# Global attention in a hybrid block: scores formed a second time with keys on partitions, maxima subtracted by the product, no transposes of probabilities

## The diff under test

Scores are formed twice. `scores_a` is now for the maxima alone, with one product a half (the keys' high part). DVE puts the negative maxima in columns of `TOPS` (`maximum_a`); once a group PE turns these columns into rows (`maxima_a`), and ACT copies the two rows of 256 queries into rows 64 and 96 of `QM`, whose rows 0 to 63 hold the high part of the group's queries (`maxima_rows`, `queries_kept`). A second product has keys on partitions (`keyed_a`): a tile of 128 keys is stationary, the 512 queries of the group move; its second half multiplies the keys' low part by `QM`, and ones in key rows 64 and 96 add the negative maximum to each query's column. ACT takes the exponential of the 128x512 result straight into the buffer that the value product reads (`keyed_out`). No probability is transposed.

The row sums, which came with the exponential, are now formed over partitions: POOL adds a group's first seven tiles (`sum_a`), DVE adds the eighth (`total_a`), PE turns the result (`total_a`), DVE reduces it (`gates_a`). The value products of a group stand in one run after its eight keyed products (`value_a`). The events that SP and others wait for at the end are changed, and the last group's totals and gates stand between the first tiles of the next stage.

The heart of the diff; line numbers of the profile of before are those of the lines with a minus.

```diff
-        PB = [sb([128, T], F, W0 + (64 + 4 * i) * KB) for i in range(2)]
+        QM = sb([128, 512], R, W0 + 64 * KB)
+        PSUMS = [sb([128, 512], F, W0 + (66 + 2 * i) * KB) for i in range(2)]
+        PTOTAL = sb([128, 512], F, W0 + 70 * KB)
+        TOPS = sb([128, 144], F, RS + 4352)
...
+        KEYS_TURNED = {g: g + 1 for g in range(NT - 1)}
+        QUERIES_TURNED = {4: 0, 5: 1, 7: 2, 8: 3, 9: 4, 10: 5, 11: 6, 12: 7}
+        VECTORS_TURNED = 13
...
             def scores_a(n):
-                    for x in range(2):
-                        m = e.matmul(ps[half], QT[:, h, tile128(i)], KTS[kv][:, x, half512(half)], start=x == 0, stop=x == 1)
+                    m = e.matmul(ps[half], QT[:, h, tile128(i)], KTS[kv][:, 0, half512(half)], start=True, stop=True)
...
-            def turn_a(n):
-                w.wait_ge(*prob[n])
-                for half in range(2):
-                    ps = bank_at(("t", n, half), 4 + half, ((prob_hi, prob_lo)[half], (n, half)))
-                    for k in range(4):
-                        m = e.transpose(ps[:, tile128(k)], PB[n % 2][:, half512(half)][:, tile128(k)], ident)
...
+            def maxima_a(g):
+                ps = bank_at(("top", g), 7, (top_row, (g, 1)))
+                w.wait_ge(*top[4 * g + 3])
+                for j in range(2):
+                    m = e.transpose(ps[:, tile128(j)], TOPS[:, 16 * j:16 * j + 128], ident)
...
+            def keyed_a(g, k):
+                kv, h, i = A_ITEMS[4 * g]
+                ps = bank_at(("keyed", g, k), 5 - k % 2, (prob, (g, k)))
+                e.matmul(ps, KTS[kv][:, 0, tile128(k)], QT[:, h:h + 2, 128 * i:128 * i + 256], start=True, stop=False)
+                w.wait_ge(*query_a[g])
+                w.wait_ge(*top_row[g, 1])
+                m = e.matmul(ps, KTS[kv][:, 1, tile128(k)], QM[:, :], start=False, stop=True)
...
+            for g in range(A_GROUPS):
+                later = 4 * g + 4 if g + 1 < A_GROUPS else None
+                maxima_a(g)
+                if later:
+                    scores_a(later)
+                    scores_a(later + 1)
+                for k in range(NT):
+                    keyed_a(g, k)
...
+                    if k == 2 and later:
+                        scores_a(later + 2)
+                    if k == 3 and g in QUERIES_TURNED:
+                        turn_head_queries(1, QUERIES_TURNED[g], (7,))
+                    if k == 5:
+                        if later:
+                            scores_a(later + 3)
+                        if g:
+                            total_a(g - 1, 7)
+                value_a(g)
+                if g:
+                    gates_a(g - 1, 4)
...
+            def keyed_out(g, k):
+                w.wait_ge(*keyed_mm[g, k])
...
+                e.activation(a_kept(g, k), psum(("keyed", g, k)), ACT.Exp).then_inc(prob.sem, prob.up((g, k)))
...
+            def total_a(g):
+                w.wait_ge(*prob_sum[g, "last"])
...
+                e.tensor_tensor(PTOTAL[:, :], PSUMS[g % 2][:, :], a_kept(g, NT - 1), ALU.add).then_inc(attn_v.sem, attn_v.up((g, "total")))
...
+            def sum_a(g):
...
+                for k in range(1, NT - 1):
+                    w.wait_ge(*prob[g, k])
+                    if k > 1:
+                        w.wait_ge(*prob_sum[g, k - 1])
+                    e.tensor_tensor(to[:, :], to[:, :] if k > 1 else a_kept(g, 0), a_kept(g, k), ALU.add).then_inc(prob_sum.sem, prob_sum.up((g, k)))
```

More of the change, by code:

```diff
@@ L806, in value_a @@
[L806 to L812, removed]
+            def maxima_a(g):
+                ps = bank_at(("top", g), 7, (top_row, (g, 1)))
+                w.wait_ge(*zero_p["tops"])
+                w.wait_ge(*top[4 * g + 3])
+                for j in range(2):
+                    m = e.transpose(ps[:, tile128(j)], TOPS[:, 16 * j:16 * j + 128], ident)
+                m.then_inc(top_tr.sem, top_tr.up(g))
@@ new lines, in total_a, with value_a @@
+            def total_a(g, b):
+                ps = bank_at(("total", g), b, (attn_v, (g, "sums")))
+                w.wait_ge(*attn_v[g, "total"])
+                for x in range(4):
+                    m = e.transpose(ps[:, tile128(x)], PTOTAL[:, tile128(x)], ident)
+                m.then_inc(total_tr.sem, total_tr.up(g))
+            def value_a(g):
+                kv = A_ITEMS[4 * g][0]
+                if g < 2:
+                    ob = bank_at(("ot", g), 6, (attn_v, (A_GROUPS - 2, "out")), (attn_v, (A_GROUPS - 1, "out"))) if g == 0 else banks[6]
+                else:
+                    ob = banks[6]
+                    w.wait_ge(*attn_v[g - 2, "out"])
+                where["ot", g] = 6
+                o = slice(256 * (g % 2), 256 * (g % 2) + 256)
@@ L823, in pe_program @@
[L823 to L846, removed]
@@ L1536, in act_program, with gates_turned, maxima_rows @@
                     wt.leave()
+            def gates_turned(g):
+                w.wait_ge(*value_mm[g, "gates"])
+                if g:
+                    w.wait_ge(*attn_v[g - 1, "out"])
+                e.activation(GTA[:, :], psum(("gates", g))[:, 0:256], ACT.Copy).then_inc(value_t.sem, value_t.up(g))
+            def maxima_rows(g):
+                w.wait_ge(*top_tr[g])
+                for s in range(2):
+                    r = 64 + 32 * s
+                    e.activation(QM[r:r + 1, 256 * s:256 * s + 256], psum(("top", g))[r:r + 1, 0:256], ACT.Copy).then_inc(
+                        top_row.sem, top_row.up((g, s)))
@@ L1543, in act_program @@
+            queries_kept(0)
             w.wait_ge(*w_hi[5, 3])
             w.wait_ge(*w_lo[5, 3])
[L1545 to L1577, removed]
```

274 lines of the change are left out of this document (193 added, 81 removed).

## The program it belongs to

```
def _gqa_blocked(q, k, v):          # q [1,1024,8,64]; k, v [1,1024,2,64]
    scale = d ** -0.5
    def block(qi):                  # 128 queries at a time
        sc = einsum('bqkgd,bskd->bkgqs', qi, k).astype(float32) * scale
        p = softmax(sc, axis=-1)
        return einsum('bkgqs,bskd->bqkgd', p, v)
o_a = _gqa_blocked(q_a, k_a, v_a) * silu(g_a)
```

## The kernel as it stood

| | us |
|---|---|
| median of 3 runs | 1789.8 (1787.21 to 1790.25) |
| the profiled execution | 1789.95 |
| its span, first to last instruction | 1787.0 |
| PE busy | 1750.1, 98% of the span |
| DVE busy | 944.7, 53% |
| ACT busy | 829.7, 46% |
| POOL busy | 403.0, 23% |
| the stage of the change | 136.5 to 346.7 |

### Its profile

The page is one execution under the profiler, slowest core; times in us unless marked ns, Lnnn a source line. Parts: engine busy times, 40 slices in busy tenths (PEclk is TensorE's granted clock), DMA queues, the critical chain, the costliest instruction groups (busy, mean ns, idle before and its releaser), DMA issues.

```text
span 1787.0 us, 38566 instructions
## 1 busy us (share of the span) xinstructions
PE 1750.1 (98%) x16237; PEld 1402.6 (78%) x16237; DVE 944.7 (53%) x1992; ACT 829.7 (46%) x1822; POOL 403.0 (23%) x395
## 2 busy tenths in 40 slices
PE   9999999999999999999999999999999999999998
PEld 8997776788888688977777777777777876668887
DVE  5667766424433617116556656556545267765513
ACT  5346666425434615225535535535533356655421
POOL 5650000011112433123223122122223201002221
PEclk9999999999999999999999999999999999999999
DMA  5144320143343152333222122122223310006432
GB/s 199 36 156 120 81 63 1 65 124 107 92 122 104 51 200 91 93 110 98 67 73 78 55 73 78 55 74 87 73 63 104 113 56 13 1 1 214 165 128 95
DMA packets 146004, 159.89 MB, mean 89 GB/s; under 512 B 15092, under 2 KB 123960, under 8 KB 145832
## 3 DMA queue, kind: packets, MB, share of 16 engines
q1 hardware_dynamic: 145800, 157.37, 27.8%
q0 software_dynamic: 32, 0.07, 0.0%
HBM read 110.53 MB, written 52.62 MB: 91 GB/s over the span
## 4 chain that ended last, share of the span: by engine, by line
PE 88%; ACT 4%; DVE 4%; DMA 1%; issue 1%; POOL 1%; SPq 0%; DVEq 0%; POOLq 0%; ACTq 0%
PE ps L1005 8%; PE ps L701 7%; PE ps L703 7%; PE ps L702 7%; PE ps L1007 7%; PE ps L1006 7%; PE ps L1123 4%; PE ps L816 4%; PE ps L795 3%; PE ps L895 3%; PE ps L897 3%; PE ps L896 3%; PE ps L803 3%; PE ps L1311 3%; PE ps L1334 2%; PE ps L1321 2%
## 5 line engine op out<-in xcount | busy, mean ns | idle before, releaser
L2858 POOL TENSOR_TENSOR t<-t,t 128x512 fp32r<-128x512 f32 x183 | 240.6, 1328 | 869.4 <-ACT t L1438 822.4
L1005 PE MATMUL ps<-t,t 128*128 128x512 f32 (+2 forms) x720 | 291.1, 404 | 1.7 <-POOL t L2858 1.5
L701 PE MATMUL ps<-t,t 128*128 128x256 f32 (+2 forms) x872 | 281.9, 323 | 1.9 <-ACT t L1445 1.0
L703 PE MATMUL ps<-t,t 128*128 128x256 f32 (+2 forms) x872 | 276.5, 317 | 0.0
L702 PE MATMUL ps<-t,t 128*128 128x256 f32 (+2 forms) x872 | 276.4, 317 | 0.0
L1007 PE MATMUL ps<-t,t 128*128 128x512 f32 (+2 forms) x720 | 268.0, 372 | 0.0
L1006 PE MATMUL ps<-t,t 128*128 128x512 f32 (+2 forms) x720 | 267.7, 372 | 0.0
L701 PEld LDWEIGHTS ps<-t,t 128*128 128x128 f32 x872 | 165.8, 190 | 15.5 <-issue 4.2
L702 PEld LDWEIGHTS ps<-t,t 128*128 128x128 f32 x872 | 166.0, 190 | 10.3 <-issue 0.4
L703 PEld LDWEIGHTS ps<-t,t 128*128 128x128 f32 x872 | 165.8, 190 | 10.4
L1005 PEld LDWEIGHTS ps<-t,t 128*128 128x128 f32 x720 | 135.5, 188 | 37.5 <-issue 14.1
(11 more groups left out here) (270 smaller groups left out, 3183.4 us busy)
## 6 DMA issues: line engine op xcount, KB each, us to landing
t<-in_w_in SPq DMA_DIRECT2D x53, 512.0 KB, 5.9
zgate_spill<-t SPq DMA_DIRECT2D x20, 512.0 KB, 3.0
tile_bias<-t SPq DMA_DIRECT2D x16, 576.0 KB
t<-tile_bias SPq DMA_DIRECT2D x8, 1152.0 KB, 5.9
t<-zgate_spill SPq DMA_DIRECT2D x16, 512.0 KB, 3.9
feat_spill<-t SPq DMA_DIRECT2D x13, 512.0 KB, 3.2
tile_bias<-band_bias SPq DMA_DIRECT2D x48, 128.0 KB
t<-values_and_gates SPq DMA_DIRECT2D x96, 64.0 KB
```

The lines of the kernel that those rows point to most:

```text
L701: e.matmul(dst, lh, rh, start=k == 0, stop=False)
L703: m = e.matmul(dst, ll, rh, start=False, stop=k == n - 1)
L1005: e.matmul(dst, lh, rh, start=k == 0, stop=False)
L2858: e.tensor_tensor(WLO[wslot(b)][:, o], WST[:, o], WHI[wslot(b)][:, o].bitcast(F), ALU.subtract).then_inc(w_lo.sem, w_lo.up((b, p)))
```

## A guess before measuring

PE's issue time was taken to bound the stage (PE 98% busy over the span). -30.4 - 4.05 + 12.3 + 1.6 + 6.4 = -14.15 us from 1789.95 gave 1775.8, so 1776; forecast 1771 to 1781, range 1766 to 1788.

## Measured

Faster: a run takes 0.91% less time than it did.

The changed kernel takes 1772.65 us (median, 1771.33 to 1774.73), the kernel before 1788.97 on the same chip: a ratio of 0.9909, 95% interval 0.9893 to 0.9925. So 12 to 16 us less; 14 had been forecast, and a time of 1771 to 1781.

A forecast was written before the change was run, and what follows sets the result against it.

The forecast's parts named there:

- PE's issue: PE's products and transposes in the changed stage: 1.9 us less a group, 30.4 us less over 16 groups.
- the collision: DVE's sum held up by POOL's addition, delaying the next maxima: 0.8 us in 8 of 16 groups, +6.4 us.
- The exchange: Keyed products waiting for ACT's exponentials over two banks: 0.3 to 1.2 us a group, +12.3 us in all.
- the rows of maxima: First keyed product's second half waiting for ACT's two one-row copies of the maxima: 0.1 a group, +1.6 us.
- The old idle: PE's idle time in the old stage, expected to go with the old waits: -4.05 us.
- No collision: Rival: DVE gets its sum in before POOL in the stage; -20.6 us, so 1769; chance 0.17.
- The exchange is longer: Rival: exponentials of 0.75 or 0.06 more per ACT hand-over, port costing more groups; 8 us more, 1784; chance 0.20.
- both: Rival: DVE and POOL collide in all groups and the ACT exchange is slow; 1790, no change; chance 0.07.
- POOL is the bound: Rival: POOL's six additions, some 14.5 us a group with DVE's sums, set the stage's pace; 1823; chance 0.08.
- Faster wide products: Rival: 512-wide products in the stage take about 131 ns instead of 227; 10 us less, 1766; chance 0.02.
- Costs taken as nothing: POOL's new memsets at the start, SP's changed waits, the last totals and gates between dense tiles: zero.

The follow-up runs named there:

- a1: The changed kernel with GpSimd's additions for a group waiting for VectorE's sum of the group before, instead of two before: 1769.66 us, ratio 0.9902.
- e1: a4 without the early transpose of the maxima; PE's waits for the exponentials 9.2 us, a wait for the maxima's copies in every group; whole time not given.
- a4: a1 plus next group's maxima transposed inside the value run and second item's wide products behind keyed tile 1: 23.4 us below the kernel before, stage 185.00.
- c2: The changed kernel with the score product for the maxima issued twice per half: 1794.08 us, against 1787.71 for the kernel before; stage 214.39.
- c4: The kernel before with one score product per half instead of two, the keys' low part left out: 1771.22 us; stage 192.02.

## Looking back

### Why the prediction was right

The forecast, 14.15 us less than 1789.95 or a ratio of 0.992, lies between the two chips' ratios, 0.991 and 0.993, and the mechanism is the one that was forecast: PE's issue falls, and part of the gain goes into two new waits. The net of the stage, -14.15, came out as -16.1. One term was clearly too large, the collision; two others missed by some 2 us each with opposite signs, and that these cancel is luck.

To split a beat, starts on PE are compared with the distance that the same kinds of neighbours keep elsewhere in these traces (wide products 0.23, transposes 0.11, 0.31 to 0.34 where fp32 work meets wide products); what is beyond it is taken as waiting. These splits are estimates.

- **PE's issue, -30.4.** The group before was read rightly: 12.2 without a turn was forecast, 12.23 measured. A group after has 10.14 of issue without a turn, 10.6 with a query turn and 10.8 with both, against 10.3 without one in the forecast. So 2.0 to 2.1 us a group go instead of 1.9, which makes 32 to 33 in sixteen groups.
- **The exchange and the rows of maxima, +12.3 and +1.6.** The exponential is 0.597 us (0.60 was taken), and the pattern is the forecast one: fewer waits where a turn stands between the keyed products. By the split, a1's groups, which have no collision, wait 0.9 us with a query turn, 1.1 with a key turn (from the third group on), 0.7 with both and 1.35 in the one with neither; with 0.1 for the rows, 0.7, 1.0, 0.4 and 1.3 were forecast. Over the first fifteen groups that is 14.5 instead of 12.6. The rows cost some 0.06 us a group and one wait of 0.73 in the last group, since four score products cover them elsewhere; e1 shows that without two of those they cost more. In a4 the wait is 0.1 with a query turn and 0.5 with a key turn alone, so a reordering takes back most of it; the net of 5.5 us (190.54 to 185.00) is smaller because the value run is split.
- **The collision, +6.4.** It is 3.5 by a1: 6 groups instead of 8, and 0.6 us instead of 0.8. The order of arrival came out as forecast: counted from the first keyed product of a group (251.83 in the second group shown above), VectorE's sum comes at 1.97 and GpSimd at 2.02, where 1.85 and 1.9 were forecast. In the first two groups with a key turn there is no late sum: the first has no sum ahead, and in the second VectorE came 0.14 us before GpSimd. The Trainium skill (SBUF — State Buffer, Who interferes with whom) has a Vector instruction with two SBUF inputs block against GpSimd's reads and a reduction not; the runs agree, 0.68 against 1.56 us for the sum, 1.21 to 1.22 us for the maxima beside GpSimd or not.
- **The old idle, -4.05,** goes with the old waits, but its share in the sum can't be told apart here: what the terms above leave over is about a microsecond, and the first and the last group lie in it.
- **Rivals.** "No collision", 1769: a1 is that kernel, and it takes 1769.66. "The exchange is longer" and "both" fall with the exponential's 0.597: the waits are some 2 us longer than forecast, not 8. (Four pairs of 0.3, half of them covered, are 0.6 a group and not 0.5, so that rival's time is 1785 rather than 1784.) "POOL is the bound" is real, but from more work than six additions: an addition takes 1.29 and the first of a group up to 1.77, so six leave 3.3 of 11.5 us, and nine leave none. "Faster wide products" falls: they follow each other at 0.23 in the chain of the changed kernel too.
- **Costs taken as nothing** stayed so: ahead of the stage PE waits 1.0 us for GpSimd, once, as before, and the span outside the stage is 1576.8 us before and 1577.1 after. The value run, taken as 3.67, is that in the timeline and 3.60 in the chain.

What the prediction did not see is where the gain comes from. It summed the group as a whole. Set out by parts, the score products that go are 29.1 us of issue, of which 18 to 20 come out as time, and everything else together costs the changed kernel 2 to 4, which c2 and c4 show.

### What to carry to other kernels

When a change both drops work and rearranges the rest, price the two apart and ask whether the drop can be had alone: here the rearrangement, as first written, costs 2 to 4 us of the stage by itself, and only a better order (a4) makes it pay. Where instructions of two engines hold each other up, the order in which they arrive decides, here by about a tenth of a microsecond, and speeding up a third engine can tip it; a wait that fixes the order is worth more than the time it seems to give away. Products that look idle in their place may be the cover of another engine's work: move them only together with what they cover.

### What was not expected of the hardware

A shorter operation made the stage longer: with exponentials of 0.385 instead of 0.597 us the beat of the query-turn groups rose from 11.49 to 11.88, since GpSimd's addition then began 0.15 us before VectorE's sum instead of 0.05 behind it. And whoever comes second is held for most of what is left of the other's work, in both directions: VectorE's sum goes from 0.68 to between 1.55 and 1.69 us in the changed kernel, as the earlier trace rows had led to expect, and GpSimd's addition from 1.28 to 1.77, which had not been expected.
